# Moving small copies, differences and a norm between engines and slots around a sparse attention

## The diff under test

The key copies KS2 go from beside slab 12 to beside slab 17, the value copies from 11 to 16, `key_low(0)` from 13 to 18, the first three bands from 14, 15, 16 to 16, 16, 17; one search bit moves from slab 16 to slab 5. The sigmoid is evicted in the phase order of the convolution, so that the gate product reads it contiguously. GpSimd (POOL) makes the low parts of all queries but the first 256 columns. The root of the convolution's norm is exp(0.5 ln(var)), two steps earlier, and its spread happens inside the attention; Silu goes ahead of the last unit's inverse of sums.

```diff
-    bits_beside = {m: 2 if m <= 10 else 3 for m in range(4, 17)}
+    bits_beside = {m: 2 if m <= 10 and m != 5 else 3 for m in range(4, 17)}
     bits_beside[16] = BITS - sum(v for m, v in bits_beside.items() if m < 16)
...
-    SQUARES_FROM, STAT_AT, MEANS_AT = len(STEPS) - 7, len(STEPS) - 2, FIRST_STEP + CONV_STEPS + 5
+    SQUARES_FROM, STAT_AT, MEANS_AT = len(STEPS) - 8, len(STEPS) - 4, FIRST_STEP + CONV_STEPS + 5
+    SPREAD_AT = STAT_AT + 3
...
-        pool.wait_ge(stack_lo, 10)
+        pool.wait_ge(ones2_set, 2)
+        for r in range(2):
+            own, other = halves(r)
+            pool.wait_ge(stack_hi, 6 + r + 1)
+            if r:
+                pool.wait_ge(stack_rest, 1)
+            pool.tensor_tensor(M2[r][other, :, 2 * P:], QT2[own, :, 2 * P:], M2[r][own, :, 2 * P:].bitcast(F32),
+                               ALU.subtract).then_inc(stack_rest, 1)
+        pool.wait_ge(stack_rest, 2)
+        pool.wait_ge(stack_lo, 8)
...
-                    step(m, dst=SIG[:, :], func=ACT.Sigmoid, waits=[(glu_ready, j)] if j else [])
+                    step(m, dst=SIG[:, :].rearrange("p (q n) -> p q n", q=PHASES) if j < PE_TILES else SIG[:, :], func=ACT.Sigmoid, waits=[(glu_ready, j)] if j else [])
...
-            if m == 12:
+            if m == 17:
                 act.wait_ge(roped, 10)
                 for r in range(2):
                     for at_p in halves(r):
...
-                norm_root()
-        for u in range(len(UNITS2)):
-            if last_step[u] + PV_BEHIND >= len(STEPS):
-                sums_inverse(u)
+                t_var.wait(act, 1)
+                act.activation(root[:, :], var[:, :], ACT.Ln).then_inc(act_seq, 1)
+                aseq.n += 1
+                aseq.wait(act)
+                t_root.inc(act.activation(root[:, :], root[:, :], ACT.Exp, scale=0.5))
         for j in range(4):
             t_hf.wait(act, 1)
...
+        for u in range(len(UNITS2)):
+            if last_step[u] + PV_BEHIND >= len(STEPS):
+                sums_inverse(u)
         act.wait_ge(att2_scaled, 2 * len(UNITS2))
...
-                pe.wait_ge(stack_lo, (3, 6, 10)[min(p // 4, 2)])
+                pe.wait_ge(stack_lo, (3, 6, 8)[min(p // 4, 2)])
+                if p == 16:
+                    pe.wait_ge(stack_rest, 2)
...
+                if n == SPREAD_AT:
+                    norm_spread(DG2)
 
         sparse_attention()
-        norm_spread(DG2)
...
-            if m == 11:
+            if m == 16:
                 dve.wait_ge(v2_turned, 1)
...
-            if m == 13:
+            if m == 18:
                 key_low(0)
...
-                dve.tensor_tensor(CUQ[:, j, :, LEAD_N:], CUQ[:, j, :, LEAD_N:], by_phase(SIG[:, :]), ALU.mult).then_inc(glu_ready, 1)
+                dve.tensor_tensor(CUQ[:, j, :, LEAD_N:], CUQ[:, j, :, LEAD_N:], SIG[:, :].rearrange("p (q n) -> p q n", q=PHASES), ALU.mult).then_inc(glu_ready, 1)
             for _ in range(bits_beside.get(m, 0)):
                 select_bit(bits.pop(0))
-            if m in (14, 15, 16):
-                band(m - 14)
+            if m == 16:
+                band(0)
+                band(1)
             if m == 17:
+                band(2)
                 select_next()
...
-            if u == -2:
-                query_low(0, rest)
+            if u == -1:
                 band(4)
-            if u == -1:
+            if u == 0:
                 key_low(1, rest)
-                query_low(1, rest)
                 band(5)
```

More of the change, by code:

```diff
@@ L342, in build @@
     odd_ready, odd_used, even_ready, even_used = sem("odd_ready"), sem("odd_used"), sem("even_ready"), sem("even_used")
-    stack_hi, stack_lo = sem("stack_hi"), sem("stack_lo")
+    stack_hi, stack_lo, stack_rest = sem("stack_hi"), sem("stack_lo"), sem("stack_rest")
     mixed_ready, mixed_mm, gated = sem("mixed_ready"), sem("mixed_mm"), sem("gated")
```

## The computation

```python
        proj = jnp.einsum('bsd,de->bse', h, w_in[i])
        q, k, v, qi, ki, wi, cu = jnp.split(proj, split_at, axis=-1)
        ...
        attn_out = _dsa_attention(q, k, v, qi, ki, wi)
        conv_out = _conformer_conv(cu, conv_w[i], conv_b[i],
                                   conv_norm_g[i], conv_norm_b[i])
        mixed = jnp.concatenate([attn_out, conv_out], axis=-1)
        x = x + gt1[:, None, :] * jnp.einsum('bse,ed->bsd', mixed, w_out[i])
```

```python
    a, g = jnp.split(u, 2, axis=-1)
    glu = a * jax.nn.sigmoid(g)
    y = lax.conv_general_dilated(glu, conv_w[:, None, :], ...) + conv_b   # 31 taps, causal, by channel
    y = _layernorm(y, norm_g, norm_b)
    return jax.nn.silu(y)
```

## Baseline

| what | us |
|---|---|
| profiled execution, its own time (its span) | 2793.15 (2791.4) |
| TensorE busy, share of the span | 2641.2, 95% |
| DVE, ACT, POOL busy | 1351.2, 836.0, 251.5 |
| TensorE waiting for DVE's low part of a slab, 1200 to 2100 us: in all, times, longest | 13.1, 3, 6.6 |
| TensorE waiting for DVE's `least_col` there | 20.9, 13, 5.1 |
| TensorE waiting for XL (output pair) there | 9.2, 4, 8.1 |
| low parts of slabs 13 to 17 start at | 1612.72, 1628.36, 1646.10, 1663.54, 1676.49 |
| beginnings of the ACT counts of two successive search bits | 1651.86 and 1655.34 |
| one copy of keys (KS, ACT, four of them) | 1.06 |
| one `key_low` subtraction (KL, DVE, two of them) | 1.12 and 1.22 |
| two copies of values (VO, DVE), together | 1.20 |
| one gate product with a strided read (CU, DVE) | 2.01 |
| one band (DVE) | 1.36 |

### One profiled run, no edit

How to read it: one execution, slowest core, us unless ns; L and a number is a source line. 1 busy time by engine, 2 the same in 40 slices (tenths; PEclk the granted TensorE clock), 3 DMA queues, 4 the chain that set the end, 5 groups by cost and what they waited for, 6 DMA issues and landing times.

```text
span 2791.4 us, 28672 instructions
## 1 busy us (share of the span) xinstructions
PE 2641.2 (95%) x11363; PEld 2088.6 (75%) x11363; DVE 1351.2 (48%) x1585; ACT 836.0 (30%) x1083; POOL 251.5 (9%) x269
## 2 busy tenths in 40 slices
PE   5999999989999999999999988898999999999996
PEld 3887667867888888888765766665878888888884
DVE  5242666356334343345748878786453232232333
ACT  3211345333112021121325575435332021120221
POOL 0000222002111121121001000211000000000000
PEclk9999999999999999999899998999999999999997
DMA  3211110214222222231310111001111111111111
GB/s 111 89 46 50 42 55 32 68 60 151 91 80 87 76 90 83 76 105 61 136 41 5 46 39 39 4 8 50 67 38 53 46 46 53 45 53 45 46 53 68
DMA packets 50376, 169.68 MB, mean 61 GB/s; under 512 B 7544, under 2 KB 11128, under 8 KB 50232
## 3 DMA queue, kind: packets, MB, share of 16 engines
q1 hardware_dynamic: 32544, 104.27, 11.4%
q0 software_dynamic: 17728, 63.98, 6.7%
HBM read 152.05 MB, written 12.68 MB: 59 GB/s over the span
## 4 chain that ended last, share of the span: by engine, by line
PE 81%; DVE 9%; ACT 5%; issue 4%; DMA 0%; SPq 0%; DVEq 0%; POOL 0%; ACTq 0%; POOLq 0%
PE G L1219 61%; PE G L1237 4%; PE G L1413 2%; PE TP L1642 2%; ACT TK L1071 2%; PE G L1560 1%; PE TP L1433 1%; PE TP L1386 1%; PE TP L1257 1%; DVE JUNK L2245 1%; PE G L1576 1%; ACT T L1057 1%; PE TP L1280 1%; PE TP L1438 1%; DVE wlo L1715 1%
## 5 line engine op out<-in xcount | busy, mean ns | idle before, releaser
L1219 PE MATMUL G<-XH,whi 128*128 128x512 f32 x1712 | 539.2, 396 | 15.2 <-DVE wlo L1715 13.1
L1219 PE MATMUL G<-XL,whi 128*128 128x512 f32 x1712 | 529.9, 391 | 0.0
L1219 PE MATMUL G<-XH,wlo 128*128 128x512 f32 x1712 | 529.8, 391 | 0.0
L768 ACT ACTIVATE whi<-raw 128x1024 fp32r<-128x1024 f32 x184 | 193.8, 1053 | 732.6 <-PE G L1219 671.0
L1219 PEld LDWEIGHTS G<-XH,whi 128*128 128x128 f32 x1712 | 319.8, 189 | 86.5 <-DVE wlo L1715 15.2
L1219 PEld LDWEIGHTS G<-XL,whi 128*128 128x128 f32 x1712 | 322.7, 189 | 67.8
L1219 PEld LDWEIGHTS G<-XH,wlo 128*128 128x128 f32 x1712 | 322.7, 188 | 67.8
L1219 PE MATMUL G<-UH,whi 128*128 128x512 f32 x1024 | 316.9, 391 | 0.0
L1219 PE MATMUL G<-UL,whi 128*128 128x512 f32 x1024 | 315.6, 389 | 0.0
L1219 PE MATMUL G<-UH,wlo 128*128 128x512 f32 x1024 | 315.5, 389 | 0.0
L1715 DVE TENSOR_TENSOR wlo<-raw,whi 128x1024 fp32r<-128x1024 f32 x184 | 224.3, 1220 | 149.4 <-ACT whi L768 149.1
(11 more groups left out here) (304 smaller groups left out, 3195.2 us busy)
## 6 DMA issues: line engine op xcount, KB each, us to landing
raw<-slabs SPq DMA_DIRECT2D x184, 512.0 KB, 3.4
ADA<-ada POOLq DMA_DIRECT2D x48, 512.0 KB, 3.8
x_spill<-XT POOLq DMA_DIRECT2D x2, 4096.0 KB, 12.9
BIAS<-tab_spill POOLq DMA_DIRECT2D x8, 960.0 KB, 4.9
XT<-xT SPq DMA_DIRECT2D x8, 512.0 KB, 10.0
XRE<-xT POOLq DMA_DIRECT2D x8, 512.0 KB, 3.9
XRE<-x_spill POOLq DMA_DIRECT2D x8, 512.0 KB, 3.7
XT<-x_spill POOLq DMA_DIRECT2D x1, 4096.0 KB, 13.8
```

The source lines that it names most:

```text
L768: act.activation(whi[b][:, :, :].rearrange("p k n -> p (k n)"), raw[b][:, :], ACT.Copy).then_inc(hi_ready, 1)
L1219: last = pe.matmul(G[b][:, half, :], w[b][:, k, :], x[:, k, half * HALF:(half + 1) * HALF], start=(at_k == 0 and n == 0), stop=(at_k == KT ...
```

## On the chip

Slower: a run takes 0.51% more time than it did.

The kernel got slower: 2805.34 us median (2796.12 to 2821.47, 20 runs) against 2792.61 us (2788.30 to 2807.27, 20 runs), a ratio of 1.0051 with a 95% interval of 1.0035 to 1.0066. The profiled execution took 2803.35 us, its span is 2801.7 us.

The account below looks back on a forecast made before the run. DVE's and ACT's waits bound the slabs, DVE paced TensorE at the attention's start, and Silu and the last inverse held its end. +3 - 7 - 2.5, about -6.5 us, gave 2786 us, range 2775 to 2797.

Parts of the forecast that it names:

- the first term: Beside slabs 5 to 18, up to the first convolution product: slab 18 ends about 3 us later, counted as +3 us.
- Beside the slabs: Slab 17 starts 5 to 6 us sooner; TensorE idles some 9 us before the first convolution product, at about 1692 us.
- The start of the attention: Two query differences of 3.35 and 3.27 us leave DVE's chain, which paces TensorE: worth 6 us, perhaps 2 more; summed as -7.
- The estimate of GpSimd's own time: At the attention's start: 13.6 us per 3072 columns, from 1.14 us for 256, done around 1742, before unit 4's need near 1750.
- Silu's earlier start: At the attention's end: Silu, formerly behind two table changes and the last inverse, starts some 6 us earlier.
- the other half of the prediction: At the end: last inverse, scaling and XH follow Silu, and the pair's fifth channel block waits; 2 to 3 us gained overall.
- The way to the other side: Longer idle before the first convolution product, falling clock and late GpSimd parts would give 2800 us; no chance of its own.

## Review

### Why the prediction was wrong

The forecast was 6.5 us less, as 3 us lost beside the slabs, 7 gained at the start of the attention and 2.5 gained at its end. Measured were 12.7 us more: 4.3, 2.3 and 6.6 us lost, by the profiles. So the first term was nearly right, and the forecast failed by 9.3 us at the start of the attention and by 9.1 us at its end.

**The main cause.** The largest single cost is that the first convolution product, whose order on TensorE is fixed between slabs 17 and 18, now waits for the value copies and band 0, which had been put behind the low part of slab 18 and the last search bit on DVE. TensorE stood 7.3 us, and the product then ran at a granted clock of 0.50 and took 6.33 us instead of 3.89: 9.8 us in all. With these two pieces alone back in their old slots the stretch from the last index score to the end of the third convolution product shrank by 9.70 us, from 199.1 to 189.4, and the ratio to the kernel before went from 1.0051 to 1.0017. Against it stand the gains of the same rearrangement and of the sigmoid's order, 5.4 us, which leaves the 4.3 us. The second cost, 6.6 us, is the end; with only the places of the norm put back (squares, statistics and spread at their old steps) it fell by 5.5 us in one profile. The third is GpSimd: the start of the attention grew by 2.3 us instead of shrinking by 7, and with the query differences on DVE again, and `key_low` and two bands in their old places, it took 2.7 less. With the value copies and band 0, the end and the query differences all put back the kernel took 2786.9 us against 2793.9 before the change.

**Beside the slabs: right in mechanism, short by the clock.** The prediction had slab 17 start 5 to 6 us sooner (5.7 measured), TensorE stand idle some 9 us until the first band came at about 1692 us (1692.2 on the time axis of the kernel before), and slab 18 end 3 us later. It ended 5.7 us later, measured from the last index score; 2.4 of the missing 2.7 us are the first product's own time at the low clock. The idle stretch was 7.3 us and not 9, because slab 17 itself took 12.8 us instead of 11.2, at a mean granted clock of 0.87 behind a wait of 1.8 us. An idle stretch was priced by its length, but what TensorE did next was dearer too.

**The start of the attention: the step that failed outright.** The prediction took two differences of 3.35 and 3.27 us out of DVE's chain and counted them as gained, with GpSimd working beside it. It did not ask what DVE would be doing in that time. GpSimd's two subtractions ran for 13.5 us. DVE's band, with two inputs in SBUF like them, was issued just after the second began, took 7.69 us instead of 1.36, and ended 1.2 us after GpSimd; the copy of the taps ahead of it took 1.14 instead of 0.46. The threshold reductions, which read one of their inputs from PSUM, took 0.29 us as before. So 6.6 us left DVE, and 6.3 us on the band and 0.7 us on the copy came back. With the subtraction back on DVE the band took 1.36 us again. That the band is held while GpSimd's subtraction runs is shown; by what means is not. The Trainium skill, in "SBUF — State Buffer", section "Who interferes with whom", gives a rule: a DVE instruction with two SBUF inputs contends with a GpSimd instruction that reads SBUF, over a port pair that one of them holds exclusively. The trace agrees: 6.3 us of blocking, to the end of GpSimd's second instruction. A further 1.8 us of the profile stand where `key_low` and band 5 (1.94 and 1.36 us) were moved between the thresholds of two units that TensorE was waiting for: these came 5.4 us apart, 3.6 before. This move was not put back alone.

The estimate of GpSimd's own time was off the other way: 13.6 us were forecast for each difference, from 1.14 us for 256 columns, and each took 6.7. That harmed nothing. The small rows were no measure for a large one: their mean hides pairs of 1.52 to 4.80 us, and even the quickest single one, 0.73 us, would have given 8.8. The Trainium skill, in "GPSIMD Engine Reference", section "4.1 Engine selection", has GpSimd about twice as slow as VectorE for element-wise work of two inputs; 6.7 against DVE's 3.35 us agrees.

**The end: Silu's earlier start, counted at 6 us, was nothing.** The prediction let Silu start some 6 us sooner, because two table changes and the last inverse no longer stood ahead of it. Measured from the start of the transfer that brings the convolution's rows it started 35.9 us later, before the change 35.8: nothing was gained. The new bound was the norm. Its statistics had gone two steps forward and its squares only one, and ACT makes them between the exponentials and the inverse of a unit; so TensorE waited 2.5 us for the last square. Statistics and the next step then ran at a granted clock of 0.51, where before they ran at full clock (3.58 against 1.89 us for the statistics). The spread came only at the last step. Meanwhile the other half of the prediction, that the inverse, its scaling and the high parts would stand behind Silu and hold the fifth channel block, came true: the block was ready 21.2 us after Silu's start, where the last block that TensorE waited for before the change came 14.8 us after it. That is 6.4 us, nearly the whole 6.6. TensorE stood 3.4 us for the block and went on at a granted clock of 0.50: 60 matmuls took 16.75 us. With the norm's places alone undone the stretch fell by 5.5 of 6.6 us: Silu started 2.7 us sooner, and the 60 matmuls took 13.92 us behind the same wait. With only the query differences on DVE again, and so the end as in the changed kernel, they took 15.51, so part of this second half may be the clock's own difference from run to run.

**The range.** It had 2797 us as its upper end, since only the slots were thought able to lose. The way to the other side that was named, a longer idle before the first product with a falling clock and late GpSimd parts, was right only in the clock: the idle stretch was shorter than forecast, the clock behind it fell, and the GpSimd parts were early and harmed DVE while they ran.

### What to carry to other kernels

Work that is moved off a bound chain still has a consumer: look up the first instruction that waits for it on every engine, and put the piece ahead of whatever else stands before that instruction's other operands. Before handing work from DVE to GpSimd, list what DVE does in the same microseconds; its operations with two SBUF inputs may stop for as long as GpSimd runs (here one of 1.36 us took 7.69). When a step of a pipeline is pulled forward on the busiest engine, pull its producers forward by at least as much, or a free-running engine becomes a waiting one and may pay in clock as well (here 2.5 us of waiting and, in most profiles, 1.7 us more in the step behind it).

### What the runs showed of the hardware

- A wait of TensorE of 7.3 us cost 2.4 us more in the next product, at a granted clock of 0.50 (1.2 GHz). A wait of 2.5 us brought 16 small matmuls from 1.89 us to between 3.47 and 3.58 in three profiles and left them at 1.95 in a fourth. Behind a wait of 3.4 us the same 60 matmuls took 16.75 us in one profile, 15.51 in another and 13.92 in a third.
- A DVE copy and a DVE product with both inputs in SBUF, beside GpSimd's subtraction, took 1.14 and 7.69 us instead of 0.46 and 1.36.
- On ACT the logarithm and the exponential of the last inverse each had a table load of 1.28 us ahead of them in both orders, behind the square root and behind Silu. So moving the inverse behind Silu saved no load of its own; the kernel with logarithm and exponential in the norm saves the one load of the square root, which stood where ACT was idle.
